# Expert slots numbered over both token tiles: 80 a pass instead of 2 x 48, first gather by matmuls with the pick, gates by tanh

**Profiler page.** The page is one execution under the profiler, slowest core; times in us unless marked ns, Lnnn a source line. Parts: engine busy times, 40 slices in busy tenths (PEclk is TensorE's granted clock), DMA queues, the critical chain, the costliest instruction groups (busy, mean ns, idle before and its releaser), DMA issues.

```text
span 1353.4 us, 21894 instructions
## 1 busy us (share of the span) xinstructions
PE 1341.2 (99%) x7427; PEld 1052.1 (78%) x7427; DVE 1093.0 (81%) x1186; ACT 924.1 (68%) x1075; POOL 171.3 (13%) x124
## 2 busy tenths in 40 slices
PE   9999999999999999999999999999999999999997
PEld 8999999999977777777777777777777777776775
DVE  6766665487588889888888988888898889879887
ACT  7545444343487777777777877777787777768776
POOL 5000000010025001202200120220022013002200
PEclk9999999999999999999999999999999999999999
DMA  9655564645499999999999999999999999999990
GB/s 311 216 177 173 185 224 153 215 156 187 156 344 387 385 375 364 377 371 380 371 376 373 367 380 364 376 363 376 380 366 369 386 360 375 381 376 372 374 380 32
DMA packets 207927, 427.40 MB, mean 316 GB/s; under 512 B 7876, under 2 KB 54020, under 8 KB 207892
## 3 DMA queue, kind: packets, MB, share of 16 engines
q1 hardware_dynamic: 205124, 417.23, 84.9%
q0 software_dynamic: 2480, 8.91, 2.4%
q10 hardware_dynamic: 288, 0.79, 0.2%
HBM read 420.09 MB, written 6.82 MB: 315 GB/s over the span
## 4 chain that ended last, share of the span: by engine, by line
PE 97%; DVE 2%; issue 0%; POOL 0%; DVEq 0%; ACT 0%; POOLq 0%
PE ps L1354 23%; PE ps L1355 23%; PE ps L1356 23%; PE ps L1117 8%; PE ps L1119 8%; PE ps L1118 8%; PE ps L1391 1%; PE ps L1179 0%; PE ps L1338 0%; DVE w_lo L798 0%; PE ps L1133 0%; DVE n_lo L805 0%; PE ps L1164 0%; PE ps L1267 0%; PE ps L1260 0%
## 5 line engine op out<-in xcount | busy, mean ns | idle before, releaser
L798 DVE TENSOR_TENSOR w_lo<-raw,w_hi 128x1024 fp32r<-128x1024 f32 x792 | 918.0, 1217 | 63.3 <-ACT w_hi L583 63.0
L583 ACT ACTIVATE w_hi<-raw 128x1024 fp32r<-128x1024 f32 x792 | 795.4, 1055 | 122.1 <-PE ps L1356 83.6
L1354 PE MATMUL ps<-w_hi,xg_hi 128*96 128x512 f32 x896 | 355.5, 397 | 1.0 <-DVE xg_lo L1035 1.0
L1356 PE MATMUL ps<-w_hi,xg_lo 128*96 128x512 f32 x896 | 352.5, 393 | 0.0
L1355 PE MATMUL ps<-w_lo,xg_hi 128*96 128x512 f32 x896 | 352.4, 393 | 0.0
L1356 PEld LDWEIGHTS ps<-w_hi,xg_lo 128*96 128x96 f32 x896 | 144.5, 161 | 62.9
L1354 PEld LDWEIGHTS ps<-w_hi,xg_hi 128*96 128x96 f32 x896 | 144.8, 162 | 60.0 <-issue 1.1
L1355 PEld LDWEIGHTS ps<-w_lo,xg_hi 128*96 128x96 f32 x896 | 144.9, 162 | 59.4
L1117 PE MATMUL ps<-n_hi,w_hi 128*128 128x258 f32 x640 | 182.6, 285 | 0.2 <-DVE n_lo L805 0.2
L1118 PE MATMUL ps<-n_lo,w_hi 128*128 128x258 f32 x640 | 181.4, 283 | 0.0
L1119 PE MATMUL ps<-n_hi,w_lo 128*128 128x258 f32 x640 | 181.1, 283 | 0.0
(11 more groups left out here) (210 smaller groups left out, 1045.7 us busy)
## 6 DMA issues: line engine op xcount, KB each, us to landing
raw<-moe_w_gate SPq DMA_DIRECT2D x112, 1024.0 KB, 7.1
raw<-moe_w_up SPq DMA_DIRECT2D x112, 1024.0 KB, 7.6
raw<-moe_w_down SPq DMA_DIRECT2D x112, 1024.0 KB, 7.9
raw<-dense_w_gate SPq DMA_DIRECT2D x14, 1024.0 KB, 5.1
raw<-dense_w_up SPq DMA_DIRECT2D x14, 1024.0 KB, 5.1
raw<-dense_w_down SPq DMA_DIRECT2D x14, 1024.0 KB, 5.0
raw<-conv_w_in SPq DMA_DIRECT2D x12, 1024.0 KB, 5.3
raw<-conv_w_out SPq DMA_DIRECT2D x4, 1024.0 KB, 5.0
```

Of the source, the lines that this page charges most:

```text
L583: nc.scalar.activation(w_hi[:, q % RING, :], raw_sub(q), ACT.Copy).then_inc(hi_done, 1)
L798: nc.vector.tensor_tensor(w_lo[:, q % RING, :], raw_sub(q), w_hi[:, q % RING, :].bitcast(F32), ALU.subtract).then_inc(lo_done, 1)
L1354: mm(o, tok_hi, wh, start=first, stop=False)
L1356: return mm(o, tok_lo, wh, start=False, stop=last_one)
```

**Starting point.**

| | before |
| --- | --- |
| time, median of 3 | 1355.3 us (1355.08 to 1355.39) |
| profiled execution, its time | 1355.27 us |
| its span in the trace | 1353.4 us |
| TensorE busy | 1341.2 us (99%), granted clock 0.998 |
| VectorE busy | 1093.0 us (81%) |
| ScalarE busy | 924.1 us (68%) |
| GpSimd busy | 171.3 us (13%) |
| HBM read, written | 420.09 MB, 6.82 MB, 315 GB/s over the span |
| TensorE in the chain that ended last | 97% |
| last matmul of the convolution, first of the experts | 368.9 us, 379.9 us |

**Task.**

```python
def swiglu(h, w_gate, w_up, w_down):
    a = jnp.einsum('btd,df->btf', h, w_gate)
    u = jnp.einsum('btd,df->btf', h, w_up)
    return jnp.einsum('btf,fd->btd', jax.nn.silu(a) * u, w_down)

def moe_swiglu(h, router, w_gate, w_up, w_down):
    logits = jnp.einsum('btd,de->bte', h, router).astype(jnp.float32)
    top_v, top_i = lax.top_k(logits, TOP_K)          # TOP_K = 2, of N_EXPERTS = 8
    top_w = jax.nn.softmax(top_v, axis=-1)
    gates = jnp.sum(jax.nn.one_hot(top_i, N_EXPERTS, dtype=jnp.float32) * top_w[..., None], axis=-2)
    out = jnp.zeros_like(h)
    for e in range(N_EXPERTS):                       # w_gate/w_up (E, 1024, 3584), w_down (E, 3584, 1024)
        out = out + gates[..., e:e + 1] * swiglu(h, w_gate[e], w_up[e], w_down[e])
    return out
```

**Patch.** An expert's tokens are numbered over both tiles, 80 to a pass. The first gather no longer turns permuted rows: it multiplies the token rows by the pick (tokens x slots, ones and zeros) in float32 and sums both tiles in PSUM. The gates come from tanh of half the gap of the two logits on ScalarE and five small operations on GpSimd, instead of exp on ScalarE and seven on VectorE. On TensorE the last logits come ahead of the last sums of squares, the counts ahead of the last turning of the residual, and the number of passes is loaded right behind the first gather. ScalarE takes out the last two residual tiles behind the first gather.

```diff
-    HALF = 48
-    CAP = (SEQ // P) * HALF
-    ROUNDS = -(-P // HALF)
+    CAP = 80
+    ROUNDS = -(-SEQ // CAP)
...
-        xg_hi = place("xg_hi", A_AH + 8192, [P, KD, TT, HALF], F32R)
+        xg_hi = place("xg_hi", A_AH + 8192, [P, KD, CAP], F32R)
... GpSimd
+            pool.wait_ge(gap_tanh, 1)
+            pool.tensor_scalar(gw[:, 2, :], gw[:, 1, :], -half, half, ALU.mult, ALU.add).then_inc(gate_step, 1)
+            pool.tensor_scalar(gw[:, 3, :], gw[:, 1, :], half, half, ALU.mult, ALU.add).then_inc(gate_step, 1)
+            pool.wait_ge(gate_step, 2)
+            first, second = (gw[:, 2 + i, :].rearrange("p (a e) -> p a e", e=1).to_broadcast([P, TT, E]) for i in range(2))
+            pool.tensor_tensor(gated[:, :, :], oh2[:, :, :], second, ALU.mult).then_inc(gate_step, 1)
+            pool.tensor_tensor(info[:, :, :, 2], oh1[:, :, :], first, ALU.mult).then_inc(gate_step, 1)
+            pool.wait_ge(gate_step, 4)
+            pool.tensor_tensor(info[:, :, :, 2], info[:, :, :, 2], gated[:, :, :], ALU.add).then_inc(gates_done, 1)
... ScalarE
-            residual_out(2)
-            residual_out(3)
+            nc.scalar.activation(warm[:, 0:1], eps, ACT.Silu)
             act.wait_ge(logit_gap, 1)
-            nc.scalar.activation(gw[:, 1, :], gw[:, 0, :], ACT.Exp).then_inc(gap_exp, 1)
+            nc.scalar.activation(gw[:, 1, :], gw[:, 0, :], ACT.Tanh, scale=0.5).then_inc(gap_tanh, 1)
...
-            gathered(0)
+            turned(0)
+            residual_out(2)
+            residual_out(3)
... VectorE
-            dve.wait_ge(root_done, 3)
-            nc.vector.reciprocal(rstd, rstd).then_inc(rstd_done, 1)
-            dve.wait_ge(rstd_done, 1)
             dve.wait_ge(lg_ready, 1)
...
             link(nc.vector.tensor_copy(ixf[:, :, :], ix[:, :, :]))
+            dve.wait_ge(root_done, 3)
+            nc.vector.reciprocal(rstd, rstd).then_inc(rstd_done, 1)
...
-                    ins = nc.vector.tensor_scalar(pick[:, tt, tt * HALF:(tt + 1) * HALF], iota[:, 0:HALF],
-                                                  slot_of[:, tt, bass.ds(t, 1)], None, ALU.is_equal)
+                    ins = nc.vector.tensor_scalar(pick[:, tt, :], iota[:, 0:CAP], slot_of[:, tt, bass.ds(t, 1)], None, ALU.is_equal)
...
-                ins = nc.vector.tensor_scalar(perm[:, tt, :], iota[:, :], place_of[:, tt, 0:1], None, ALU.is_equal)
... TensorE
             for i in range(2 * TT):
                 if i == 2:
-                    statistics(KD // 2 - 1)
+                    logits(KD // 2 - 1)
+                    squares(KD // 2 - 1)
...
+            mm(ps[:, 6, 32:32 + E], before[:, :], mask[:, 0, :], start=True, stop=True)
+            mm(ps[:, 6, 32 + E:32 + 2 * E], before[:, :], mask[:, 1, :], start=True, stop=False)
+            mm(ps[:, 6, 32 + E:32 + 2 * E], ones[:, :], mask[:, 0, :], start=False, stop=True).then_inc(pos_ready, 1)
             turn(X, N_META, 2, RT_BANK, racc_turned)
             turn(X, N_META, 3, RT_BANK, racc_turned)
...
             def gather():
-                for tt in range(TT):
-                    pe.wait_ge(hn_done, 3 + tt)
-                    pe.wait_ge(racc_done, 2)
-                    for c in range(KD):
-                        last = mm(ps[:, G_BANK[tt] + c // 4, (c % 4) * P:(c % 4 + 1) * P], hn[:, tt, c * P:(c + 1) * P],
-                                  perm[:, tt, :], start=True, stop=True, is_transpose=True)
-                    last.then_inc(gath_ready, 1)
+                for c in range(KD):
+                    if c % 4 == 0:
+                        pe.wait_ge(hn_done, c // 2 + 2)
+                    for tt in range(TT):
+                        last = mm(ps[:, G_BANK[0] + c // 4, (c % 4) * CAP:(c % 4 + 1) * CAP], hn[:, tt, c * P:(c + 1) * P],
+                                  pick[:, tt, :], start=tt == 0, stop=tt == TT - 1)
+                    if c % 4 == 3:
+                        last.then_inc(gath_ready, 1)
...
-            pe.wait_ge(perm_done, 1)
+            pe.wait_ge(pick_done, 1)
             gather()
-            fill_wait(2, 4)
-            pe.wait_ge(ids_done, 2 + TT)
-            pe.wait_ge(pick_done, 1)
-            pe.wait_ge(gates_done, TT)
-            slots_of(0)
             pe.wait_ge(route_done, 1)
             n_pass = pe.value_load(npass[0:1, 0:1], min_val=E, max_val=ROUNDS * E)
+            fill_wait(2, 2)
+            pe.wait_ge(ids_done, 2 + TT)
+            pe.wait_ge(gates_done, 1)
+            slots_of(0)
...
+                    if s == 1:
+                        pe.wait_ge(racc_done, 2 * TT)
```

More of the change, by code:

```diff
@@ L124, in build_encoder @@
         hn = place("hn", A_AH, [P, TT, D], F32)
-        perm = place("perm", A_AL, [P, TT, P], F32)
-        xg_hi = place("xg_hi", A_AH + 8192, [P, KD, TT, HALF], F32R)
-        xg_lo = place("xg_lo", A_AL + 8192, [P, KD, TT, HALF], F32R)
+        xg_hi = place("xg_hi", A_AH + 8192, [P, KD, CAP], F32R)
+        xg_lo = place("xg_lo", A_AL + 8192, [P, KD, CAP], F32R)
         mT_hi = place("mT_hi", A_AH + 12288, [P, 4, CAP], F32R)
@@ L162, in build_encoder @@
         rank = place("rank", region(64), [P, TT, E], F32)
-        rest = place("rest", region(64), [P, TT, E], F32)
-        place_of = place("place_of", region(8 * (ROUNDS * E + 4)), [P, TT, ROUNDS * E + 4], F32)
+        gated = place("gated", region(64), [P, TT, E], F32)
         gw = place("gw", region(64), [P, 4, TT], F32)
@@ L167, in build_encoder @@
         over = place("over", region(32), [P, ROUNDS - 1], F32)
+        assert CAP <= P
         next_slots = place("next_slots", region(32), [P, 3], F32)
@@ L248, in build_encoder @@
         logit_gap = sem("logit_gap")
-        gap_exp = sem("gap_exp")
+        gap_tanh = sem("gap_tanh")
+        gate_step = sem("gate_step")
         gates_done = sem("gates_done")
@@ L255, in build_encoder @@
         hn_done = sem("hn_done")
-        pick_zero = sem("pick_zero")
         arena_zero = sem("arena_zero")
-        perm_done = sem("perm_done")
         pick_done = sem("pick_done")
@@ L311, in loaded @@
             return 16 * (dense + a_pass * ahead + expert_slot[:j + 1].count(slot)) + 16 * a_pass * t
-        def gathered_in(tt):
-            bank = G_BANK[tt]
-            return ps[:, bank:bank + 2, :].rearrange("p b (k t) -> p (b k) t", t=P)[:, :, 0:HALF]
         def turned_in(b):
@@ L517, in _ @@
             pool.wait_ge(sub_done, 2 * G_CI)
-            pool.memset(pick[:, :, :], 0.0).then_inc(pick_zero, 1)
-            pool.memset(pick_now[:, :, :], 0.0).then_inc(pick_zero, 1)
             pool.memset(y_rows[:, :], 0.0).then_inc(arena_zero, 1)
@@ L531, in _ @@
             pool.dma_start(hn_dram.rearrange("(a p) d -> p a d", p=P), hn[:, :, :]).then_inc(hn_stored, 16)
+            half = 0.5
+            pool.wait_ge(gap_tanh, 1)
[7 more added lines that the diff above has]
+            pool.tensor_tensor(info[:, :, :, 2], info[:, :, :, 2], gated[:, :, :], ALU.add).then_inc(gates_done, 1)
             pool.wait_ge(racc_done, 2 * TT)
@@ L709, in _ @@
                                      ACT.Copy, scale=rstd[:, tt:tt + 1]).then_inc(hn_done, 1)
-            residual_out(2)
-            residual_out(3)
+            nc.scalar.activation(warm[:, 0:1], eps, ACT.Silu)
             act.wait_ge(logit_gap, 1)
-            nc.scalar.activation(gw[:, 1, :], gw[:, 0, :], ACT.Exp).then_inc(gap_exp, 1)
[L715 to L719, removed]
-                for tt in range(TT):
-                    act.wait_ge(gath_ready, TT * t + tt + 1)
-                    nc.scalar.activation(xg_hi[:, :, tt, :], gathered_in(tt), ACT.Copy).then_inc(xg_hi_done, 1)
+            nc.scalar.activation(gw[:, 1, :], gw[:, 0, :], ACT.Tanh, scale=0.5).then_inc(gap_tanh, 1)
             def turned(t):
@@ L726, in turned @@
                     act.wait_ge(gath_ready, 2 * t + b + 1)
-                    nc.scalar.activation(xg_hi[:, 4 * b:4 * b + 4, :, :], turned_in(b), ACT.Copy).then_inc(xg_hi_done, 1)
+                    nc.scalar.activation(xg_hi[:, 4 * b:4 * b + 4, :], turned_in(b), ACT.Copy).then_inc(xg_hi_done, 1)
             def y_out(t):
@@ L735, in y_out @@
                                          scale=slot_gate[0:CAP]).then_inc(y_done, 1)
-            gathered(0)
+            turned(0)
+            residual_out(2)
+            residual_out(3)
+            act.dma_start(gfin[:, :], final_norm.rearrange("(a d) -> a d", a=1).to_broadcast([P, D])).then_inc(final_in, 16)
             act.wait_ge(route_done, 1)
@@ L980, in _ @@
             link(nc.vector.tensor_tensor(oh2[:, :, :], numbers, ixf[:, :, 1:2].to_broadcast([P, TT, E]), ALU.is_equal))
-            link(nc.vector.tensor_tensor(mask[:, :, :], oh1[:, :, :], oh2[:, :, :], ALU.add))
-            nc.vector.tensor_scalar(rest[:, :, :], mask[:, :, :], -1.0, 1.0, ALU.mult, ALU.add).then_inc(mask_done, 1)
+            nc.vector.tensor_tensor(mask[:, :, :], oh1[:, :, :], oh2[:, :, :], ALU.add).then_inc(mask_done, 1)
```

(58 more changed lines are left out.)

**After the run.** New time over old: 0.998, so close to no change.

| | before | after |
| --- | --- | --- |
| time, median | 1355.2 us (1355.08 to 1355.39) | 1351.19 us (1351.02 to 1357.0, 8 runs) |
| ratio | | 0.998, 95% interval 0.9972 to 0.9989 |
| span of the profiled execution | 1353.4 us | 1349.2 us |
| last matmul of the convolution starts | 368.96 us | 368.99 us |
| first expert matmul starts | 379.91 us | 379.64 us |

The time fell by 4.0 us or 0.30%.

What follows compares the result with a forecast made beforehand. The prediction took TensorE to bound the kernel where the change acts (99% busy, 97% of the chain of waits). Its sum was 1355.3 - 4.3 (turnings and slots' numbers) + 0.5 (router) = 1351.5 us, range 1349.7 to 1354.0 us.

Steps and rivals of the forecast that it cites:

- Turnings, forecast -4.0 us: Expert passes: 80 moving columns instead of 96 make each turning about 69 ns, 14 ns less, over 288 turnings 4.0 us.
- a bound: Turnings: the load's floor at full clock would be about 60 ns; between that and 83 ns time should follow columns.
- wait for nothing: Expert stage: TensorE, 99% busy, waits for nothing, so only shortening its own instructions or the router's chain counts.
- The slots' numbers: Expert passes: with a narrower load they may give 0.3 us.
- The load lies under the matmul before; from 96 to 80 slots these don't change.: 4,032 expert matmuls: slots are the stationary side, its load hidden, so their 0.23 us spacing stays from 96 to 80 slots.
- The router, forecast +0.5 us: Router's chain before the experts: net 0.5 us slower, between 0.5 us faster and 2 us slower.
- The gather: Router: 16 float32 matmuls of two records each, 0.114 us a record, 3.6 us in all, 1.8 us more than before.
- what leaves the path: Router: logits ahead of the squares and permutation gone from VectorE, about 1.2 us, and the earlier load of the number of passes.
- The gates on GpSimd: Router: GpSimd's five gate operations may end late.
- The rival of a second round of passes: Expert stage: an expert has more than 80 tokens, eight more passes of 120 us each, about 2,312 us; chance 5%.

**Why the prediction was right, and which of its steps were not.**

**The main cause.** The kernel became 4.0 us faster mainly because the 288 turnings of the expert passes move 80 columns instead of 96, as there are 80 slots instead of 96. Four of them take 0.28 us in the chain instead of 0.33; all turnings together make 0.41 us of each of the eight passes, the slots' numbers (four short matmul records that hand out the next pass's slots) another 0.05, 0.03 went the other way, and a pass fell from 120.19 to 119.75 us, 3.5 us in all. The 512-column matmuls between them kept their mean distance (pitch): 231.3 ns before and after. That is an account of where the time went. The number of slots bears it out: with 96 slots and everything else of the change the time was 1355.15 us, with 112 slots 1358.9 us, so 80 to 96 to 112 slots cost 4.0 and 3.8 us, against 288 x 13.1 ns = 3.8 us by the turnings' own pitch (70, 83, 96 ns). Undoing one width alone does not: with only the turnings put back to 96 columns the kernel took 1351.9 us, 0.7 of the 4.0. The turnings' own time did come back there (0.34 us a pass), and 0.28 us left at another place, the matmuls of the down projection, whose pitch fell from 231.6 to 230.1 ns. Why it fell is open, and so the share of the turnings is shown for their own intervals and not for the whole.

**Turnings, forecast -4.0 us.** The size was right: 14 ns each forecast, 13 measured. The forecast had set a bound: the load of 128 columns that each turning needs would not hold it above about 60 ns, by turnings at the start of the kernel. With 72 slots a turning took 63 ns, so the load did not hold it above that. The lower clock that this bound took from the start of the kernel is read from the pace alone (213 ns for a turning of 128 columns there, 109 ns at the router); the granted clock of that stretch stands in the trace as 1.00. Some 0.5 us was given back at the ends of the passes, where the forecast had TensorE wait for nothing. It waits for the copies of the turned blocks there: from the last turning to the next expert matmul pass 309 ns before and 369 ns after, against 28 ns with turnings of 128 columns, which are long enough to cover the copies. So that interval of 12 turnings lost 85 ns instead of about 160. The slots' numbers gave 0.4 us, forecast 0.3.

**"The load lies under the matmul before; from 96 to 80 slots these don't change."** True of the net result, and not true as a rule. With the turnings left at 80 columns and only the stationary side of the gate and up matmuls widened, the kernel took 1355.3 us at 96 columns (in seven of eight blocks) and 1357.9 us at 128, pitch 231.9 and 232.3 ns. With only the turnings widened from 80 to 96 it took 1351.9 us, not the 1354.8 that their own time asks for, since the pitch fell to 230.8 ns; at 88 columns it took 1350.55 us, less than with 80. At 72 slots the pitch rose to 232.1 ns and ate more than the shorter turnings gave. A shift of 0.6 ns over 4,032 matmuls is 2.4 us, more than half of the whole effect. So the sum came out, by luck, because two kernels that differ in both widths happened to have the same pitch, and the runs that separate the widths do not add up: by the lengths of the passes, on the four corners of 80 and 96, the stationary side alone would carry 3.1 us and the turnings alone 0.4. What speaks against giving the gain to the stationary side is that more of it did not cost more where both widths grew (112 slots: 231.1 ns; 96 slots: 231.3), and less of it did not gain (72 slots: 232.1). The runs that widened the stationary side alone also let each load reach into the next block and wrote more rows, and no run separates that.

One part of the load's price can be seen directly, right behind the turnings. From the first expert matmul there to the next pass 272 ns with both widths at 80, 284 with turnings of 96, 290 with 96 stationary columns, 288 with both at 96, and 315 with 128 stationary columns and turnings of 80. So the wider of the two about sets this distance, and both must shrink for it to shrink: from 80 to 128 stationary columns the load grew by 40 ns and the distance by 43. The matmul ahead is a short turning here, and the wider load is not hidden under it. Over six such places this is 0.10 us of the 0.38 us by which 96 stationary columns lengthened a pass; most of the rest is pitch.

What the traces show of this pitch: single distances lie between 224 and 240 ns and mostly repeat from pass to pass within 1 ns at the same place; the kernel before and the one with 96 slots, with different routers, have the same mean; TensorE never waited for weights, as VectorE finished each piece 1.2 us or more before its first matmul in every trace; the layout in PSUM plays no part (1351.06 us with the turned blocks 96 columns apart and turnings of 80). What in TensorE's alternation of loads and matmuls makes one pattern of timing 0.6 ns slower than another stays open.

The Trainium skill, "TensorE: Matmul & The Clock Gate", section "LDWEIGHTS (loading the stationary operand)", lets a load grow with its columns at 1/1.2 ns each; as an estimate from that, 16 columns make 13 ns. The trace agrees with the slope, 162 to 148 ns from 96 to 80 columns, at about twice the level.

**The router, forecast +0.5 us, measured -0.3.** The gather was priced right (3.6 us forecast, 3.65 measured, 1.8 us more than before). The term that was too small is what leaves the path: the forecast gave 1.2 us for it. Before, VectorE's chain ran without a break from the ranks at 374.53 us over the permutation, the counts and the gates to 378.31 us, then took out both halves of the gather (0.98 us) and TensorE stood another 0.62 us, where the program has it load the number of passes. After, VectorE waits for TensorE instead; only the second half is left behind the gather (0.45 us on ScalarE, 0.50 on VectorE), and 0.24 us pass to the first expert matmul. The gates on GpSimd, feared to be late, were 1.2 us early. The new router has nearly no effect on the whole: with 96 slots it took 1355.15 us against 1355.2.

**Not in the sum:** 0.4 us behind the last turnings, where the last copies out of PSUM are among what got shorter (two of VectorE's took 0.81 instead of 0.89 us). **The rival of a second round of passes** (2,312 us) did not come: eight passes, as 896 matmuls of each kind on the gathered tokens show. Errors of -0.8 us at the router and -0.4 at the end stood against +0.7 in the passes. That the total, 1351.5 us, came within 0.3 us of the measured 1351.2 while its terms did not is luck too.

**What to carry to other kernels.**

Find the operand that moves: a width that costs nothing as the stationary side of long matmuls may be paid in full in the transposes around them, 0.8 ns a column here. Price such small matmuls by their distance in the chain, not by their duration (13 ns of 245). When thousands of matmuls run back to back, their pitch is a term too: here it wandered by up to 1.6 ns between variants of the same work, 6 us, so a gain of 0.3% from a change of sizes needs its neighbours measured, and undoing one part need not give back that part's share. Narrow such matmuls and the loads behind them together: behind the turnings the wider of the two set the distance.

**What the runs showed of the hardware that was not expected.**

**The clock dropped at the router in some executions.** The kernel before ran at a mean granted clock of 0.998 or 0.999 in all 64 runs that stood beside the experiments. Of the changed kernel 2 of 8 runs, and of its variants with the gather 80 or 72 columns wide 4 of 10 (turnings of 96), 4 of 10 (96 stationary), 3 of 10 (72 slots), 2 of 6 (turnings of 128), 1 of 10 (128 stationary) and 2 of 10 (turnings of 88), showed 0.993 or 0.994, and their spans were 5.6 to 6.0 us longer. With 96 slots 2 of 10 and with 112 slots 1 of 6 showed 0.996, with spans 3.2 us longer; none of 7 did with turnings of 80 columns and blocks 96 apart. One profile caught it. Windows of the kernel with 96-column turnings (stretch, us, busy time of PE, PEld, DVE, ACT, POOL, granted clock, DMA share, GB/s):
```profile
372.00:374.00 2.00, 1.94 (x16) 1.71 (x15) 1.08 (x8) 1.75 (x4) 0.00 (x0) 0.84 0.00 0
374.00:387.00 13.00, 13.00 (x57) 11.93 (x56) 4.12 (x17) 6.74 (x12) 3.81 (x9) 0.50 0.84 281
387.00:390.00 3.00, 3.00 (x14) 1.89 (x13) 3.00 (x3) 2.33 (x3) 0.00 (x0) 0.99 1.04 413
```
Its chain of waits there:
```profile
375.90 6.95 PE ps L1303 x32
...
384.19 0.62 PE ps L1329
384.81 0.43 PE ps L1330
```
From 373.4 to 387.0 us TensorE ran at 1.2 GHz instead of 2.4: the gather took 6.95 instead of 3.65 us, the first expert matmuls came every 0.43 instead of 0.23 us. Ahead of the fall TensorE had done eight matmuls of a single moving column, then eight turnings of 128 columns, then nothing until the router's mask was there (0.33 us from the start of the last turning to that of the next matmul), then six records of 8 columns. The kernel before has 8-column matmuls in place of the single-column ones, 16 turnings in place of eight, 0.41 us to the next start, and records of 16 columns. Which of the differences lets the clock fall was not tried.

**A gather by float32 matmuls is held by its load.** Its records of 80 moving columns (3.65 us for 32) and of 96 (3.66 us) came 0.114 us apart, those of 8 columns in the logits 0.112, all with loads of 128 columns. The records of the slots' numbers, with 3 moving columns, came 65, 71, 85 and 98 ns apart with loads of 72, 80, 96 and 112 columns, and a straight line through these gives 112 ns at 128. The turnings, with loads of 128 columns too, came as close as 63 ns; their loads lasted 141 ns in the trace, the gather's 192.
